# A fifth block of each down projection as seven products, and the plain rest token by token

## The chip, the cores and the metric

The kernel runs on one core of one Trainium2 chip. The metric is the device time of one execution in microseconds (us); the median of repeated runs counts. Engine names in the profile: PE is TensorE's matmul stream, PEld its weight loads, DVE is VectorE, ACT is ScalarE, POOL is GpSimd, and SP is SyncE, whose queue issues most of the loads.

## The reference, cut to what matters

Two transformer blocks run over 512 tokens of width 1024 in float32. The first block has two feed-forward stages, ffn1 and ffn2, of width 2816, and the change touches their second matmul (the down projection by `w_down`, 2816 x 1024) and what follows it:

```python
def _swiglu(xn, w_gate, w_up, w_down):
    return (jax.nn.silu(xn @ w_gate) * (xn @ w_up)) @ w_down
...
f = _swiglu(_rmsnorm(h, ffn1_pre_g[i]), ffn1_w_gate[i], ffn1_w_up[i], ffn1_w_down[i])
h = h + 0.5 * _rmsnorm(f, ffn1_post_g[i])
```

The `_rmsnorm` behind the projection needs the sum of squares of a token over all 1024 columns of f. Behind ffn1 comes a token mixer, behind ffn2 a gated embedding; both begin with another `_rmsnorm` of h and a matmul by a 1024-row weight.

## The kernel before, in words

**Exact products from pairs.** Each float32 operand is split into a high part and a rest of the reduced type that TensorE takes at full rate. ACT writes the high part (`whi`, `xh`, `hid_hi`, `mixh`), DVE subtracts it from the original and writes the rest (`wlo`, `xl`, `hid_lo`, `mixl`). A product is three matmuls: high x high, high x rest, rest x high. The weights come in units of 2 x 128 rows by 512 columns (512 KB). A unit lies in one of four slots (`SLOTS`); unit n may be loaded, or written by ACT, only when the matmuls of unit n-4 have read that slot. SP issues the loads in the order of the units, ACT (`split_hi`) and DVE (`split_lo`) split them in the same order, up to two units (`AHEAD`) ahead of where they stand in their own program. All engines run programs written out by hand; each does its work strictly in that order and waits on counters of the others.

**The feed-forward stage.** Eleven tiles g = 0 to 10 of 256 hidden columns are made one after the other. A tile takes four units of 24 matmuls; its gate and up halves build up in four PSUM banks `G[0..3]`. DVE's and ACT's `behind(g)` then scales them, applies silu, multiplies, and splits the result.

**The down projection.** The 22 hidden k-tiles of 128 rows are taken in two ways. The first `FAST` = 4 blocks of four k-tiles (tiles g = 2q and 2q+1 make block q) go by Strassen's scheme in Winograd's form: seven products P1 to P7 of sums and differences of halves stand for eight half-sized products. Each product is a `step` of 12 matmuls and one weight unit, slipped between the units of the tiles behind (`step_behind`). The left sums are DVE's (`mixr`, then pieces a, b and s of `mixh`/`mixl`); the right sums are made in memory by POOL's accumulating DMAs (`chain`, `pair_sum`). The steps write four banks `X[0..3]`, P1, P6, P7 and P4 into X[0:2], P5, P3 and P2 into X[2:4], and `gather` adds a bank to the accumulator f (token-major, `ft(i, c)`: token block i of 128, column half c of 512). P1 of the next block may overwrite X[0:2] only after P4's banks were gathered. The other six k-tiles (`HT`, tiles 8 to 10) are a plain matmul ("dn", column half c = 0, then c = 1, four token blocks each).

**The crossing to the next stage.** `evict(c, i)` (DVE) adds bank G[i] to f; ACT squares it with a sum (`square_f`), takes a square root over both halves (`root_f`), DVE inverts it (`factor_f`), and both engines scale f (`norm_f`, half c = 0 by ACT, c = 1 by DVE). PE transposes f (`turn_f`, half 0 for token blocks 0 and 1, half 1 for 2 and 3) into the X banks; DVE adds it to h (`add`), ACT and DVE split the new h (`take`, `lo`) into the operand of the next stage. In the kernel before, the c = 0 half is evicted and squared while PE works on c = 1, and the last 12 matmuls of each token block at c = 1 stand together, with `turn_f` half 0 before the last six. `cross` is the order of this work on ACT and on DVE; in it each engine also splits units of the next stage.

Of the kernel before, what the change touches and what calls it, by code (L numbers as in the profile page):

```python
# [12 lines left out]
T = 512  # L13
D = 1024
# [106 lines left out]
def two_blocks(nc, A, out):  # L121
    ctx = ExitStack()
    with ctx:
# [67 lines left out]
        chain = [at(f"chain{i}", [128, 1024], F32, o) for i, o in enumerate((sq_o, vnt_o))]  # L191
        hid_hi = at("hid_hi", [128, 6, T], F32R, ah_o)
        hid_lo = at("hid_lo", [128, 6, T], F32R, ah_o + 12288)
        pemb_hi = at("pemb_hi", [128, 2, T], F32R, m_o)
# [124 lines left out]

        def ffn_units(name, wg, wu, wd):  # L320
            for g in range(11):
                c = g * 256
                unit_nos[name, "gu", g] = []
                for u in range(4):
                    unit_nos[name, "gu", g].append(len(units))
                    units.append((plain(wg, [(c, c + 256)])(2 * u, 2) + [
                        (p0, p1, k, m, 256, w, src) for p0, p1, k, m, o, w, src in plain(wu, [(c, c + 256)])(2 * u, 2)], 2, 512))
                    if u == 3:
                        end_of[len(units) - 1] = ((name, "gu", g), 3)
                    if step_behind(g, u):  # L330
                        q, product = step_behind(g, u)
                        n = len(units)
                        step_unit[name, q, product] = n
                        end_of[n] = ((name, "fast", q, product), 1)
                        if product in ("P2", "P3"):
                            units.append(([(0, 128, 0, 2, 0, 512, down_block(name, q, 1, product == "P3"))], 2, 512))
                        else:
                            made[n] = (name, q, product)
                            units.append((None, 2, 512))
                plan[name, "gu", g] = (unit_nos[name, "gu", g][0], KD, 512)  # L340
            for c in range(2):
                add_units((name, "dn", c), plain(wd, [(c * 512, c * 512 + 512)], FAST * 512), 22 - 4 * FAST, 512, 3)

# [109 lines left out]
        PT = {"p": tiles_of(pemb_hi, pemb_lo, "p", 2), "p2": tiles_of(bh, bl, "p2", 2, 4)}  # L453
        HT = {name: tiles_of(hid_hi, hid_lo, name, 6) for name in ("ffn1", "ffn2")}

# [79 lines left out]
        def ft(i, c):  # L535

            return ftok[:, i, c * 512:(c + 1) * 512]
# [19 lines left out]
        def added_last(name, c, i):  # L557

            return freed(name, FAST - 1, (("P2", "P3"), ("P4", "P7"))[i // 2][c], i % 2)

# [15 lines left out]
        def tensor(pe):  # L576
# [148 lines left out]
            def ffn(name, x, post, hooks, pumps=(), head=False):  # L725
                for g in range(11):
                    steps = {(2 * u, 3): lambda of=step_behind(g, u): step(name, *of) for u in range(4) if step_behind(g, u)}
                    gemm((name, "gu", g), x, 4, order=[0, 2, 1, 3], pumps=pumps if g else (), hooks=steps if g else hooks,
                         head=head and g == 0, by_k=name == "ffn1" and g == 0)
                    g_free[:] = [[(scaled, (name, g, m))] for m in range(4)]  # L730
                for c in range(2):
                    gemm((name, "dn", c), HT[name], 4, by_token=True, tail=c == 1, hooks=tail_hooks(post, 2) if c else None)
                    g_free[:] = [[(f_scaled, (name, 1, c, i))] for i in range(4)]

            def step(name, q, product):

                banks = X[0:2] if product in ("P1", "P6", "P7", "P4") else X[2:4]
                held = {"P6": (q, "P1"), "P7": (q, "P6"), "P4": (q, "P7"), "P3": (q, "P5"), "P2": (q, "P3"), "P1": (q - 1, "P4"),
                        "P5": (q - 1, "P2")}[product]
# [3 lines left out]
                for j in range(2):  # L743
# [4 lines left out]
                    for t in range(2):  # L748
                        if j == 0 and held[0] >= 0:
# [472 lines left out]
        def scalar(act):  # L1222
# [33 lines left out]
            def root_f(st, i, bias=None):  # L1256

                act.wait_ge(squared, (st, 1, i))
                if bias is None:
                    act.wait_ge(scaled, (st, "bias"))  # L1260
                act.activation(rpost[:, i:i + 1], ss1[:, i:i + 1], ACT.Sqrt, bias=bias0[:, i:i + 1] if bias is None else bias,
# [85 lines left out]
            def ffn(name, post, pre, gain, head, hooks, pumps=(), first=0):  # L1347
# [42 lines left out]
                for g in range(1, 11):  # L1390
                    for u in range(4):
# [12 lines left out]
                        elif u == 3:  # L1404
                            behind(g, n + 1)
                for c in range(2):
                    along((name, "dn", c), 4, ahead, leave=c)
                    if c:
                        sqrt_soon()
                        break  # L1410
                    for i in range(4):
                        act.wait_ge(f_scaled, (name, 1, c, i))
                        square_f(post, c, i)

                def factor(i):
                    act.wait_ge(f_scaled, (name, 1, 1, i))
                    square_f(post, 1, i)
                    root_f(post, i)
                cross(post, pre, gain, head, factor)


# [430 lines left out]
        def vector(dve):  # L1852
# [60 lines left out]
            def cross(st, pre, post_gain, gain, head, evict):  # L1913
# [3 lines left out]
                first = plan[head][0]  # L1917
                if st != "p4":
                    dve.wait_ge(squared, (st, 0, 3))
# [132 lines left out]
            def ffn(name, st, post, pre, gains, head, hooks, pumps=(), first=0):  # L2052
                def evict(c, i):
                    dve.wait_ge(acc_done, ((name, "dn", c), i))
                    dve.wait_ge(*added_last(name, c, i))
                    dve.tensor_tensor(ft(i, c), G[i][:, :], ft(i, c), ALU.add).then_inc(*f_scaled.event((name, 1, c, i)))

# [67 lines left out]
                for g in range(1, 11):  # L2125
                    for u in range(4):
# [12 lines left out]
                        elif u == 3:  # L2139
                            behind(g, n + 1)  # L2140
                for c in range(2):
                    along((name, "dn", c), 4, ahead, leave=c)
                    if c == 0:
                        for i in range(4):
                            evict(0, i)
                cross(post, pre, *gains, head, lambda i: evict(1, i))

# [860 lines left out]
```

## Time and profile before

| | us |
|---|---|
| median of 3 runs | 1532.97 (1532.94 to 1533.69) |
| the profiled execution | 1533.72 |
| its span from first to last instruction | 1532.0 |
| PE busy | 1521.8 (99%) |
| DVE busy | 898.2 (59%) |
| ACT busy | 632.4 (41%) |
| POOL busy | 130.7 (9%) |

The profiled execution is 0.75 us above the median. About 1.7 us of its time lies outside the span. Matmul records overlap: a 512-column matmul is recorded with 0.39 us, but follows the one before it by 0.227 us (12 in 2.72 us), and this spacing is what one costs. The 7686 matmuls fill the span almost wholly.

### The profile page before, as it was taken

Reading aid. Unit: us, or ns where it says so; the run is one execution under the profiler, and the core shown is the slowest. Engines: PE = TensorE matmul, PEld = TensorE weight load, DVE = VectorE, ACT = ScalarE, POOL = GpSimd, SP = SyncE. Lnnn points to the kernel's source line nnn. Section 1 sums busy time; section 2 is a strip of 40 time slices with the busy share of each in tenths; the row PEclk is TensorE's granted clock in tenths of the full one; section 3 lists DMA queues with packets and bytes.
Section 4 is the critical chain, followed back from the end, with each engine's and each line's share of the span. In section 5 each row is a group of like instructions: output and inputs, shape, how many; then the busy total and the mean of one; then the engine's idle time right before and its main releaser. Section 6 shows DMA issues by size and latency. Waiting matters only on the chain.

```text
span 1532.0 us, 19180 instructions
## 1 busy us (share of the span) xinstructions
PE 1521.8 (99%) x7686; PEld 1259.4 (82%) x7686; DVE 898.2 (59%) x1439; ACT 632.4 (41%) x992; POOL 130.7 (9%) x150
## 2 busy tenths in 40 slices
PE   9999999999999999999999999999999999999998
PEld 7888888888888888888888888888888877777886
DVE  6556655657546633434855665565747465767645
ACT  6343333336433333323634433333655441544345
POOL 1101001001013400100100100100100010001100
PEclk9999999999999999999999999999999999999999
DMA  5556355432332322323245636533222452212322
GB/s 180 125 145 167 115 152 131 111 102 85 95 93 87 96 83 83 96 96 110 83 124 144 145 111 151 130 112 102 88 78 87 96 115 54 52 47 56 124 83 96
DMA packets 132441, 161.91 MB, mean 106 GB/s; under 512 B 19288, under 2 KB 87008, under 8 KB 132352
## 3 DMA queue, kind: packets, MB, share of 16 engines
q1 hardware_dynamic: 122080, 138.56, 29.8%
q0 software_dynamic: 10272, 22.12, 7.9%
q8 instruction: 61, 1.00, 0.3%
q14 instruction: 28, 0.23, 0.1%
HBM read 158.56 MB, written 2.10 MB: 105 GB/s over the span
## 4 chain that ended last, share of the span: by engine, by line
PE 96%; DVE 2%; ACT 2%; issue 0%; DMA 0%; POOL 0%; POOLq 0%; ACTq 0%; DVEq 0%
PE G L58 77%; PE X L58 16%; PE X L61 2%; PE G L61 1%; ACT sq_t L64 0%; DVE prb L76 0%; ACT prb L64 0%; ACT whi L64 0%; DMA raw<-in_w_in_dram 0%; DVE wlo L70 0%; DVE xl L73 0%; DVE ptr L67 0%; DVE f L70 0%; ACT xh L64 0%; DVE tmp_t L76 0%
## 5 line engine op out<-in xcount | busy, mean ns | idle before, releaser
L70 DVE TENSOR_TENSOR wlo<-raw,whi 128x1024 fp32r<-128x1024 f32 (+3 forms) x245 | 294.8, 1206 | 351.4 <-ACT whi L64 351.0
L58 PE MATMUL G<-xh,whi 128*128 128x512 f32 (+1 forms) x1168 | 455.2, 391 | 0.0
L58 PE MATMUL G<-xl,whi 128*128 128x512 f32 (+1 forms) x1168 | 449.8, 387 | 0.4 <-DVE xl L73 0.4
L58 PE MATMUL G<-xh,wlo 128*128 128x512 f32 (+1 forms) x1168 | 449.5, 387 | 0.4 <-DVE wlo L70 0.4
L64 ACT ACTIVATE whi<-raw 128x1024 fp32r<-128x1024 f32 (+3 forms) x245 | 251.6, 1030 | 404.9 <-DMA raw<-in_ffn_w_up_dram 189.3
L58 PEld LDWEIGHTS G<-xl,whi 128*128 128x128 f32 x1168 | 219.3, 188 | 45.6 <-DVE xl L73 0.8
L58 PEld LDWEIGHTS G<-xh,whi 128*128 128x128 f32 x1168 | 219.2, 188 | 43.8 <-issue 0.8
L58 PEld LDWEIGHTS G<-xh,wlo 128*128 128x128 f32 x1168 | 219.5, 188 | 43.4 <-DVE wlo L70 0.9
L58 PE MATMUL G<-whi,xh 128*128 128x512 f32 (+2 forms) x256 | 96.9, 378 | 0.0
L58 PE MATMUL G<-whi,xl 128*128 128x512 f32 (+2 forms) x256 | 95.2, 372 | 0.3 <-DVE xl L73 0.3
L58 PE MATMUL G<-wlo,xh 128*128 128x512 f32 (+2 forms) x256 | 94.7, 370 | 0.0
L58 PE MATMUL X<-whi,mixh 128*128 128x512 f32 x224 | 87.1, 389 | 0.0
L58 PE MATMUL X<-wlo,mixh 128*128 128x512 f32 x224 | 87.1, 389 | 0.0
L58 PE MATMUL X<-whi,mixl 128*128 128x512 f32 x224 | 87.1, 389 | 0.0
L64 ACT ACTIVATE act_t<-act_t 128x512 f32<-128x512 f32 x70 | 44.0, 632 | 90.8 <-DVE act_t L70 90.8
L70 DVE TENSOR_TENSOR wlo<-chain,whi 128x1024 fp32r<-128x1024 f32 x32 | 39.1, 1221 | 50.0 <-ACT whi L64 50.0
L103 POOL DMA_DIRECT2D chain<-in_ffn_w_down_dram x24 | 28.6, 1193 | 416.5 <-DVE wlo L70 416.5
L64 ACT ACTIVATE whi<-chain 128x1024 fp32r<-128x1024 f32 x32 | 33.7, 1053 | 69.0 <-DMA chain<-in_ffn_w_down_dram 63.0
L70 DVE TENSOR_TENSOR f<-f,X 128x512 f32<-128x512 f32 x96 | 61.3, 680 | 0.0
L70 DVE TENSOR_TENSOR act_t<-G,rpre 128x512 f32<-128x512 f32 x68 | 46.4, 685 | 18.3 <-PE G L58 18.0
L58 PEld LDWEIGHTS G<-whi,xl 128*128 128x128 f32 x256 | 48.1, 188 | 8.7 <-DVE xl L73 0.8
L58 PEld LDWEIGHTS G<-whi,xh 128*128 128x128 f32 x256 | 48.1, 188 | 8.3 <-issue 0.9
(301 smaller groups left out, 2131.1 us busy)
## 6 DMA issues: line engine op xcount, KB each, us to landing
raw<-in_w_in_dram SPq DMA_DIRECT2D x55, 512.0 KB, 3.7
raw<-in_ffn_w_gate_dram SPq DMA_DIRECT2D x88, 256.0 KB, 2.9
raw<-in_ffn_w_up_dram SPq DMA_DIRECT2D x88, 256.0 KB, 3.1
raw<-in_ffn_w_down_dram SPq DMA_DIRECT2D x28, 512.0 KB, 3.7
chain<-in_ffn_w_down_dram POOLq DMA_DIRECT2D x24, 512.0 KB, 5.8
raw<-in_w_in_dram SPq DMA_DIRECT2D x12, 384.0 KB, 3.2
chain<-in_ffn_w_down_dram SPq DMA_DIRECT2D x8, 512.0 KB, 4.9
pair_sum<-in_ffn_w_down_dram SPq DMA_DIRECT2D x8, 512.0 KB, 4.8
```

Of the source, the lines that this page charges most:

```text
L58: return self.e.matmul(out, lhs, rhs, start=start, stop=stop, skip_group_check=onto) if self.e else Idle()
L61: return self.e.transpose(*a) if self.e else Idle()
L64: return self.e.activation(*a, **kw) if self.e else Idle()
L70: return self.e.tensor_tensor(*a) if self.e else Idle()
L103: return self.e.dma_start(out, src, accum_op=ALU.add) if self.e else Idle()
```

## The change: what it does

`FAST` becomes 5, so 20 of the 22 k-tiles go as products and one tile (g = 10, two k-tiles) stays plain. Steps P1, P5, P6 and P7 of the fifth block (q = 4) stand behind the four units of tile 10; P3, P2 and P4 (`LAST_STEPS`) follow behind the tile. P2 of this block writes G[0:2], and P3 stays in X[2:4]: the plain products of token blocks 0 and 1 are added onto these banks in PSUM, so neither P2 nor P3 is gathered. The plain part then goes token block by token block, both column halves each (`down_last`), six matmuls per half, and `turn_f` half 0 stands before the last six. `evict`, the squares and the sums become one order by token block (`square_token`, `token`), with an own bias for each block's square root.

```diff
-        FAST = 4
+        FAST = 5
+        LAST_STEPS = ("P3", "P2", "P4")
         def step_behind(g, u):
+            if g == 10:
+                return 4, ("P1", "P5", "P6", "P7")[u]
             k = 4 * (g % 2) + u
-            return (g // 2 - 1, PRODUCTS[k - 1]) if 2 <= g < 2 + 2 * FAST and k else None
+            return (g // 2 - 1, PRODUCTS[k - 1]) if 2 <= g and k else None
...
-                for c in range(2):
-                    gemm((name, "dn", c), HT[name], 4, by_token=True, tail=c == 1, hooks=tail_hooks(post, 2) if c else None)
-                    g_free[:] = [[(f_scaled, (name, 1, c, i))] for i in range(4)]
+                for product in LAST_STEPS:
+                    step(name, FAST - 1, product)
+                for i in range(4):
+                    for c in range(2):
+                        if i == 3 and c:
+                            for t in range(2):
+                                pe.wait_ge(*freed(name, FAST - 1, "P4", t))
+                            turn_f(post, 0)
+                        down_last(name, i, c)
+            def down_last(name, i, c):
+
+                bank = G[2 * (i - 2) + c] if i > 1 else X[2 + i] if c else G[i]
+                n = plan[name, "dn", c][0]
+                if i == 2:
+                    pe.wait_ge(f_scaled, (name, 1, 0, c))
+                elif i == 3:
+                    pe.wait_ge(scaled, (name, 10, 2 + c))
+                pe.wait_ge(w_lo, n)
+                for kk in range(2):
+                    hi, lo, key = HT[name][kk]
+                    pe.wait_ge(x_hi, key)
+                    pe.wait_ge(x_lo, key)
+                    wv = [w[:, kk * 512:(kk + 1) * 512] for w in parts_of(n)]
+                    for wi, xv in ((0, hi), (1, hi), (0, lo)):
+                        t = pe.matmul(bank[:, :], xv[:, i * 128:(i + 1) * 128], wv[wi],
+                                      i > 1 and not kk and not wi and xv is hi, kk == 1 and xv is lo, i < 2)
+                t.then_inc(*acc_done.event(((name, "dn", c), i)))
...  (ACT)
+                def factor(i):
+                    if i > 1:
+                        square_token(0, i)
+                    square_token(1, i)
+                    root_f(post, i)
+                    if i == 0:
+                        square_token(0, 1)
+
+                act.wait_ge(w_lo, step_unit[name, FAST - 1, "P4"])
+                square_token(0, 0)
+                ahead(plan[name, "dn", 0][0])
                 cross(post, pre, gain, head, factor)
...  (DVE)
+                ahead(step_unit[name, FAST - 1, "P3"])
+                gather(*stepped)
+                ahead(step_unit[name, FAST - 1, "P2"])
+                ahead(step_unit[name, FAST - 1, "P4"])
+                gather(FAST - 1, "P4")
+                evict(0, 0)
+                ahead(plan[name, "dn", 0][0])
+
+                def token(i):
+                    if i == 2:
+                        evict(0, 2)
+                    evict(1, i)
+                    if i == 0:
+                        evict(0, 1)
+                    if i == 2:
+                        evict(0, 3)
+                    dve.wait_ge(squared, (post, 0, i))
+                    dve.tensor_scalar(bias0[:, i:i + 1], ss0[:, i:i + 1], 1.0 / D, EPS, ALU.mult,
+                                      ALU.add).then_inc(*scaled.event((post, "bias", i)))
+                cross(post, pre, *gains, head, token)
```

What stands on DVE at the end of ffn1, from the split of the plain part's weights to the scaling of token block 0; f is the accumulator, `post` holds the sums and factors of the norm. Before:

```order
L70 TENSOR_TENSOR f_56<-G3,f_56 128x512 [waits f_scaled,acc_done]
L70 TENSOR_TENSOR wlo_58<-raw_57,whi_59 128x1024 [waits w_hi] x2
L76 TENSOR_SCALAR post_82<-post_82 128x4 [waits squared]
L70 TENSOR_TENSOR f_56<-G0,f_56 128x512 [waits acc_done]
L85 RECIPROCAL post_82<-post_82 128x1 [waits rooted]
L76 TENSOR_SCALAR f_56<-f_56,post_82 128x512 [waits r_done]
L70 TENSOR_TENSOR f_56<-G1,f_56 128x512 [waits acc_done]
L70 TENSOR_TENSOR wlo_58<-raw_57,whi_59 128x1024 [waits w_hi]
```

And now:

```order
L70 TENSOR_TENSOR wlo_58<-raw_57,whi_59 128x1024 [waits w_hi] x2
L70 TENSOR_TENSOR f_56<-f_56,X0 128x512 [waits acc_done]
L70 TENSOR_TENSOR f_56<-f_56,X1 128x512 [waits acc_done]
L70 TENSOR_TENSOR f_56<-G0,f_56 128x512 [waits acc_done]
L70 TENSOR_TENSOR wlo_58<-raw_57,whi_59 128x1024 [waits w_hi]
L70 TENSOR_TENSOR f_56<-X2,f_56 128x512 [waits f_scaled,acc_done]
L70 TENSOR_TENSOR f_56<-G1,f_56 128x512 [waits acc_done]
L76 TENSOR_SCALAR post_82<-post_82 128x1 [waits squared]
L85 RECIPROCAL post_82<-post_82 128x1 [waits rooted]
L76 TENSOR_SCALAR f_56<-f_56,post_82 128x512 [waits r_done]
L70 TENSOR_TENSOR f_56<-X3,f_56 128x512 [waits f_scaled,acc_done]
```

The split of the next stage's first unit (the single `wlo` row) now stands between the two evictions of token block 0, and the evictions of the c = 0 half, which stood ahead of this piece, stand in it.

What stands on ACT at the same place, from the table load for the square root on; `sq_t,post<-f` is a square with its sum, `post<-post` the square root, `f<-f,post` the scaling. Before:

```order
L64 ACT_TABLE_LOAD
L64 ACTIVATE lnr_80<-eps_75 128x1
L64 ACTIVATE sq_t_62,post_82<-f_56 128x512 [waits squared,f_scaled]
L64 ACTIVATE post_82<-post_82 128x1 [waits scaled,squared]
L64 ACTIVATE f_56<-f_56,post_82 128x512 [waits r_done]
L64 ACTIVATE whi_59<-raw_57 128x1024 [waits unit_read,raw_in3]
```

And now:

```order
L64 ACT_TABLE_LOAD
L64 ACTIVATE lnr_80<-eps_75 128x1
L64 ACTIVATE sq_t_62,post_82<-f_56 128x512 [waits f_scaled,w_lo]
L64 ACTIVATE whi_59<-raw_57 128x1024 [waits acc_done,raw_in1]
L64 ACTIVATE sq_t_62,post_82<-f_56 128x512 [waits f_scaled]
L64 ACTIVATE post_82<-post_82 128x1 [waits scaled,squared]
L64 ACTIVATE sq_t_62,post_82<-f_56 128x512 [waits f_scaled]
L64 ACTIVATE f_56<-f_56,post_82 128x512 [waits r_done]
L64 ACTIVATE whi_59<-raw_57 128x1024 [waits acc_done,raw_in2]
```

Two squares of the c = 0 half and the split of the first unit have moved in between the table load and the scaling of block 0.

What stands on DVE behind tile 9 of ffn1, from the rest of left piece a to the gathering of the fourth block's P4 out of X0 and X1:

```order
L70 TENSOR_TENSOR mixl0_95<-tmp_t_61,mixh0_93 128x256 [waits x_hi]
L70 TENSOR_TENSOR wlo_58<-raw_57,whi_59 128x1024 [waits w_hi]
L70 TENSOR_TENSOR mixl0_95<-tmp_t_61,mixh0_93 128x512 [waits x_hi]
L70 TENSOR_TENSOR mixl0_95<-mixr_97,mixh0_93 128x1024 [waits x_hi]
L70 TENSOR_TENSOR f_56<-f_56,X0 128x512 [waits acc_done]
L70 TENSOR_TENSOR f_56<-f_56,X1 128x512 [waits acc_done]
```

This is the order that stood behind tiles 1, 3, 5 and 7 before; behind tile 9 there were only the two rests of `hid_lo`, a split and the gathering. PE's step P1 of the block, which waits for these last two rows, stands behind one unit of tile 10, and stood behind two units of tiles 2, 4, 6 and 8.

## Rows read from the trace of the kernel before

**Rows 1.** The page: busy time of PE, and the chain that ended last by engine

```profile
PE 1521.8 (99%) x7686; PEld 1259.4 (82%) x7686; DVE 898.2 (59%) x1439; ACT 632.4 (41%) x992; POOL 130.7 (9%) x150
PE 96%; DVE 2%; ACT 2%; issue 0%; DMA 0%; POOL 0%; POOLq 0%; ACTq 0%; DVEq 0%
```

**Rows 2.** The chain in order of time: start, us, engine, tile, line, count

```profile
241.56 2.72 PE X L58 x12
...
255.16 2.72 PE X L58 x12
...
306.84 53.05 PE G L58 x234
...
969.12 2.72 PE X L58 x12
```

**Rows 3.** Timeline, DVE behind tile 7 of ffn1, then of ffn2: start, us

```profile
240.68 1.22 DVE L70 TENSOR_TENSOR wlo<-raw,whi 128x1024 fp32r<-128x1024 f32 x1 [0.33 <-ACT whi L64]
241.83 0.68 DVE L70 TENSOR_TENSOR act_t<-G,rpre 128x512 f32<-128x512 f32 x1
...
250.22 1.27 DVE L70 TENSOR_TENSOR f<-f,X 128x512 f32<-128x512 f32 x2
...
968.25 1.23 DVE L70 TENSOR_TENSOR wlo<-raw,whi 128x1024 fp32r<-128x1024 f32 x1 [0.17 <-ACT whi L64]
...
977.79 1.27 DVE L70 TENSOR_TENSOR f<-f,X 128x512 f32<-128x512 f32 x2
```

**Rows 4.** Timeline, one weight unit from SP's issue through ACT to DVE

```profile
266.07 0.37 SPq L100 DMA_DIRECT2D raw<-in_ffn_w_down_dram  x1
...
269.90 1.06 ACT L64 ACTIVATE whi<-raw 128x1024 fp32r<-128x1024 f32 x1 [1.91 <-DMA raw<-in_ffn_w_down_dram]
...
271.00 1.22 DVE L70 TENSOR_TENSOR wlo<-raw,whi 128x1024 fp32r<-128x1024 f32 x1 [0.55 <-ACT whi L64]
```

**Rows 5.** Timeline, DVE in the crossing behind ffn1

```profile
353.12 0.69 DVE L70 TENSOR_TENSOR f<-G,f 128x512 f32<-128x512 f32 x1 [2.04 <-PE G L58]
354.92 0.17 DVE L85 RECIPROCAL post<-post 128x1 f32<-128x1 f32 x1 [1.12 <-ACT post L64]
355.12 0.49 DVE L76 TENSOR_SCALAR f<-f,post 128x512 f32<-128x512 f32 x1
...
356.83 1.23 DVE L70 TENSOR_TENSOR wlo<-raw,whi 128x1024 fp32r<-128x1024 f32 x1 [0.30 <-ACT whi L64]
...
360.36 0.87 DVE L73 SCALAR_TENSOR_TENSOR h<-X,half,h 128x256 f32<-128x256 f32 x2 [1.11 <-PE X L61]
...
364.00 0.87 DVE L73 SCALAR_TENSOR_TENSOR xl<-h,cols,xh 128x256 fp32r<-128x256 f32 x2
```

**Rows 6.** Timeline, ACT in the same crossing

```profile
353.84 0.63 ACT L64 ACTIVATE sq_t<-f 128x512 f32<-128x512 f32 x1 [2.59 <-DVE f L70]
...
354.60 0.30 ACT L64 ACTIVATE post<-post 128x1 f32<-128x1 f32 x1
...
355.75 1.04 ACT L64 ACTIVATE whi<-raw 128x1024 fp32r<-128x1024 f32 x1
...
358.16 0.73 ACT L64 ACTIVATE f<-f,post 128x512 f32<-128x512 f32 x1 [0.43 <-DVE post L85]
...
360.88 0.91 ACT L64 ACTIVATE xh<-h,cols 128x256 fp32r<-128x256 f32 x2 [0.55 <-DVE h L73]
```

**Rows 7.** Timeline, PE in the same crossing

```profile
359.49 0.40 PE L58 MATMUL G<-whi,hid_lo 128*128 128x512 f32 x1
359.73 1.91 PE L61 MATMUL X<-ident,f 128*128 128x128 f32 x16
...
364.67 0.40 PE L58 MATMUL G<-whi,xl 128*128 128x512 f32 x1
```

**Rows 8.** Issues of accumulating DMAs: KB each, median us to landing

```profile
chain<-in_ffn_w_down_dram POOLq DMA_DIRECT2D x24, 512.0 KB, 5.8
```

**Rows 9.** A stretch behind the last matmul: busy time of each engine, granted clock

```profile
1526.00:1529.00 3.00, 0.00 (x0) 0.00 (x0) 1.98 (x6) 2.49 (x8) 0.00 (x0) 1.00 0.01 1
```

More of the change, by code:

```diff
@@ L320, in ffn_units, with add_step @@
         def ffn_units(name, wg, wu, wd):
+            def add_step(q, product):
+                n = len(units)
+                step_unit[name, q, product] = n
+                end_of[n] = ((name, "fast", q, product), 1)
+                if product in ("P2", "P3"):
+                    units.append(([(0, 128, 0, 2, 0, 512, down_block(name, q, 1, product == "P3"))], 2, 512))
+                else:
+                    made[n] = (name, q, product)
+                    units.append((None, 2, 512))
             for g in range(11):
@@ L330, in ffn_units @@
                     if step_behind(g, u):
[L331 to L339, printed above, removed]
+                        add_step(*step_behind(g, u))
                 plan[name, "gu", g] = (unit_nos[name, "gu", g][0], KD, 512)
+            for product in LAST_STEPS:
+                add_step(FAST - 1, product)
             for c in range(2):
@@ L453, in two_blocks @@
         PT = {"p": tiles_of(pemb_hi, pemb_lo, "p", 2), "p2": tiles_of(bh, bl, "p2", 2, 4)}
-        HT = {name: tiles_of(hid_hi, hid_lo, name, 6) for name in ("ffn1", "ffn2")}
+        HT = {name: tiles_of(hid_hi, hid_lo, name, 2) for name in ("ffn1", "ffn2")}
         def along(group, tiles, ahead, background=None, pumps=(), hooks=None, leave=0):
@@ L748, in step @@
                     for t in range(2):
-                        if j == 0 and held[0] >= 0:
+                        if j == 0 and plain_bank:
+                            pe.wait_ge(scaled, (name, 10, t))
+                        elif j == 0 and held[0] >= 0:
                             pe.wait_ge(*freed(name, *held, t))
@@ L1259, in root_f @@
                 if bias is None:
-                    act.wait_ge(scaled, (st, "bias"))
+                    act.wait_ge(scaled, (st, "bias") if st == "p2" else (st, "bias", i))
                 act.activation(rpost[:, i:i + 1], ss1[:, i:i + 1], ACT.Sqrt, bias=bias0[:, i:i + 1] if bias is None else bias,
@@ L1405, in ffn, with square_token @@
                             behind(g, n + 1)
[L1406 to L1413, printed above, removed]
+                for product in LAST_STEPS:
+                    ahead(step_unit[name, FAST - 1, product])
+                sqrt_soon()
+                def square_token(c, i):
+                    act.wait_ge(f_scaled, (name, 1, c, i))
+                    if i:
+                        act.wait_ge(squared, (post, c, i - 1))
+                    act.activation(sqs[c], ft(i, c), ACT.Square,
+                                   accum_out=(ss1 if c else ss0)[:, i:i + 1]).then_inc(*squared.event((post, c, i)))
                 def factor(i):
-                    act.wait_ge(f_scaled, (name, 1, 1, i))
-                    square_f(post, 1, i)
+                    if i > 1:
+                        square_token(0, i)
+                    square_token(1, i)
                     root_f(post, i)
+                    if i == 0:
[3 more added lines that the diff above has]
+                ahead(plan[name, "dn", 0][0])
                 cross(post, pre, gain, head, factor)
@@ L1917, in cross @@
                 first = plan[head][0]
[L1918 removed]
+                if st == "p2":
                     dve.wait_ge(squared, (st, 0, 3))
@@ L2055, in evict @@
                     dve.wait_ge(*added_last(name, c, i))
-                    dve.tensor_tensor(ft(i, c), G[i][:, :], ft(i, c), ALU.add).then_inc(*f_scaled.event((name, 1, c, i)))
+                    bank = G[2 * (i - 2) + c] if i > 1 else X[2 + i] if c else G[i]
+                    dve.tensor_tensor(ft(i, c), bank[:, :], ft(i, c), ALU.add).then_inc(*f_scaled.event((name, 1, c, i)))
                 def gate(g):
@@ L2140, in ffn @@
                             behind(g, n + 1)
[L2141 to L2146, printed above, removed]
+                ahead(step_unit[name, FAST - 1, "P3"])
[17 more added lines that the diff above has]
+                cross(post, pre, *gains, head, token)
             def start_lo(k):
```

11 lines of the change are left out of this document (8 added, 3 removed).

## The prediction

> **What bounds the kernel now.** I read the page first: PE is busy for 1521.8 of 1532.0 us and carries 96% of the chain that ended last [rows 1]. So a matmul taken out is worth its spacing, provided that nothing else then makes PE wait. Next I read the chain in order of time around the down projections. A step is 12 matmuls in 2.72 us, and the plain projection with the last tile runs 53.05 us for 234 matmuls [rows 2]: 0.227 us each in both, with no gap. Whatever stands around PE there is covered today, so every gap that the change opens is a loss in full. Last I read the timelines of DVE, ACT and PE at the three places where the order changes: behind an odd tile [rows 3], at a weight unit's way from SP's issue to DVE [rows 4], and in the crossing to the next stage [rows 5 to 7]. There PE starts the transposes at 359.73, 0.24 us after its last matmul, while ACT's scaling of token block 1, for which they wait, ended at 358.16 + 0.73 = 358.89. The cover that is left today is 0.8 us.
>
> **What the change removes.** A block of four k-tiles takes 4 x 2 x 4 x 3 = 96 plain matmuls, and 7 x 12 = 84 as products. Twelve matmuls go per stage, 24 in all: 24 x 0.227 = 5.44 us [rows 2]. Four evictions per stage are saved as P2 and P3 stay in PSUM; they are DVE's and not on the path.
>
> **What it adds off the path.** The fifth block's left sums and splits fall on tiles 8 and 9, where DVE and ACT do what they do behind tiles 0 to 7 today, and PE shows no gap there. The right sums follow the same accumulating DMAs, 5.8 us to land [rows 8]; between P1, P5 and P6 lie 8.16 us of PE each, and between P6 and P4 there are 24 + 36 matmuls, 13.6 us. I put them at nothing; uncovered, each would cost at most what 5.8 us exceeds its distance.
>
> **First stall: P1 behind tile 10's first unit.** P1 overwrites X0 and X1, which hold the last block's P4 until DVE has gathered them. Today P1 stands 2.72 + 10.88 us behind the tile's end (241.56 to 255.16 [rows 2]), and the gathering begins at 250.22, its first half ending 0.68 later at 250.90 [rows 3]; it never shows. Now P1 stands behind one unit, due at 241.56 + 8.16 = 249.72. The gathering comes after a chain of DVE work without a gap from 241.83 on. That chain may begin 0.33 sooner, since the split before it is P1's own, of finished sums, and need not wait for a load as at 240.68. So 250.57 against 249.72, 0.85 late; PE would have issued some 0.17 before the earlier matmul's recorded end (spacing 0.24, duration 0.40 [rows 7]) and needs about 0.05 for the signal: 1.05 us. In ffn2: 977.79 + 0.68 - 0.17 = 978.30 against 969.12 + 8.16 = 977.28 [rows 2, 3]: 1.02 + 0.2 = 1.2. Bounds per stage: 0.4, if DVE gains all of that 0.33 twice, and 1.4, if nothing. I take 1.05 and 1.2.
>
> **Second stall: the first transposes.** I walk the new order in us from the end of tile 10's matmuls, when P7 starts. PE needs 10.88 for P7, P3, P2 and P4, and 1.36 for each half of a token block: block 0 ends at 13.6, block 1 at 16.3, block 2 at 19.0, and the transposes can issue at 20.2. The other side starts with a load. The last weight unit lies in P3's slot, read at 5.44; from issue to ACT's split passes 269.90 - 266.07 = 3.83, the split takes 1.06, DVE's rest 1.2 [rows 4]: DVE ends at 11.6. It gathers P4 (two adds, 0.6 apart) to 12.7 and evicts half 0 of block 0 to 13.4 (0.69 [rows 5]). ACT squares it and only then, 0.63 later, splits the next stage's first unit, 14.1 to 15.1 (as 355.75 follows 355.12, 1.04 long [rows 6]); DVE, which stands at that unit, ends its rest at 16.35 and only now evicts half 1 of block 0 and half 0 of block 1, to 17.6. Square, 0.76 later the root (353.84 to 354.60), 0.32 later the inverse (354.92): 17.0, 17.8, 18.1 [rows 5, 6]. ACT squares half 0 of block 1 before it scales block 0 (to 19.3), splits a second unit to 20.3, squares half 1 of block 1 and takes its root at 21.0; DVE's rest of that unit runs to 21.55, as at 356.83, so the inverse comes at 21.5 and the scaling of block 1 ends at 22.4. The transposes start at 22.45 and not at 20.2: 2.2 us. It can't be under 1.8, since block 0's own matmuls end at 12.24 and the same chain hangs on them; were the last load to take 5.8, as an accumulating one does [rows 8], it would be about 4.
>
> **Third stall: the next stage's third k-tile.** Its rest is needed 364.67 - 359.73 = 4.94 us after the transposes start [rows 7], so at 27.4. DVE must first evict three pieces where one stood (22.1 to 24.0) and make a bias; its adds to h start at 24.1, 1.65 after the transposes began, where today it is 360.36 - 359.73 = 0.63 [rows 5, 7]. ACT has two squares and a root until 24.5 before its first split of h (two in 0.91 [rows 6]). Then, with adds and rests 0.4 apart [rows 5], DVE meets the bias of block 3, which waits for a square that ACT comes to at 27.4 and ends at 28.15 after its scaling; the rest of k-tile 2 stands behind it and ends at 28.8. That is 1.4 late. Bounds: 0.7 if that square comes earlier by one operation of ACT, and 2.1 if later by one. The second half of the transposes comes 0.6 after its scaling and shows nothing.
>
> **The sum.** 1.05 + 1.2 + 2 x 2.2 + 2 x 1.4 = 9.4 us of new waits against 5.44 saved: 4.0 slower. In the profiled execution 1533.72 + 4.0 = 1537.7; the median shown lies 0.75 lower, so 1537.0. By the low ends (0.8 + 3.6 + 1.4 = 5.8) the change costs 0.4, by the high ones without the late load (2.8 + 5.2 + 4.2 = 12.2; 2.6 for the second) 6.8.
>
> **The rivals.** *The saved matmuls show.* DVE and ACT are busy for 59% and 41% only, and if the crossing's extra work fits into their gaps, PE runs on: 1532.97 - 5.44 = 1527.5; if only the first stall or half of the others stays, some 1530. It decides where the waits of a stage sum to less than 1.2 us, for then over 3.07 us are left. Against it speaks that the second stall alone has a floor of 1.8, fixed by PE's own matmuls and a chain of operations that all have rows; for it, that I may have mistaken where an engine really waits. *A draw.* The waits come out a quarter shorter than worked out, 7.0, or the third or the first vanishes: 1533 to 1535.5. *The loads are late.* After tile 10 four units of 512 KB are asked for 2.72 us apart; today a plain unit has 24 matmuls. If each takes 5.8 us, the second stall grows by 2 us per stage: 1541.
>
> *The clock falls.* PE would stand for 2.2 us and then transpose for 1.7 without a matmul. Had it to run at 1.2 GHz afterwards, the 24 matmuls behind, 5.44 us, would take 10.9: 11 us more in both stages, 1548. But behind the last matmul the granted clock was 1.00 in 3 us in which PE had nothing to do [rows 9]. The Trainium skill ("TensorE: Matmul & The Clock Gate", section "HAM oscillation — how this bites in real kernels") says that a PE that waits between bursts is put back to the lower clock and starts the next burst cold, which speaks against this change; the trace's idle stretch does not show it at such a length.
>
> **How the numbers follow.** Forecast (waits of 7.5 to 11.5 us, 1535 to 1539): 0.55. Draw: 0.24. The saved matmuls show: 0.10. Late loads: 0.08. The clock: 0.03. About 0.2%, 3.07 us, is what a measurement of this kernel can tell from no change: slower begins at 1536.0, faster ends at 1529.9. Three quarters of the forecast and both late cases lie above: 0.53. Faster: 0.11. The rest, 0.36, is the same. The range 1531.0 to 1541.0 leaves out the gain at its full size, the worst loads and the clock; the forecast's own range is 1535 to 1539.
>
> **What would show it.** PE should have 24 matmuls fewer and three kinds of gaps per stage: about 1 us before P1 of the fifth block, ended by DVE's add of X0 to f; about 2.2 us before the first transposes, ended by ACT's scaling of f; about 1.4 us inside the next stage's first 12 matmuls, ended by DVE's `xl`. Right is the walk if DVE's rest of the next stage's first unit ends some 16 us after tile 10. I am wrong if the gap before the transposes is under 1 us, if the last plain unit is split much before 11 us, or if PE waits at a product for a right sum.

## The result and the profile after

The changed kernel takes 1537.91 us (median of 8 runs, 1536.85 to 1538.05), the kernel before 1533.62 in the same session (8 runs, 1532.85 to 1534.02). The ratio is 1.0028, with a 95% interval of 1.0018 to 1.0039: slower by 4.3 us. The profiled execution took 1538.04 us, with a span of 1536.3.

The page of the changed kernel, the lines that answer to [rows 1], and the granted clock in 40 slices:

```profile
PE 1518.4 (99%) x7662; PEld 1254.2 (82%) x7662; DVE 925.1 (60%) x1491; ACT 640.9 (42%) x1002; POOL 140.1 (9%) x158
PEclk9999999999999999999999999999999999999999
PE 90%; DVE 4%; ACT 3%; DMA 1%; issue 1%; SPq 0%; POOL 0%; DVEq 0%; ACTq 0%; POOLq 0%
```

The 24 matmuls are gone and PE is busy for 3.4 us less, yet the span is 4.3 longer, and PE's part of the chain that ended last fell from 96% to 90%. PE now waits for DVE and ACT. Over the whole changed kernel three kinds of its waits have grown, with total, count and longest:

```profile
PE X L61 <- ACT f L64: 3.3, 3, 1.6
PE G L58 <- DVE xl L73: 2.9, 4, 1.2
PE X L58 <- DVE f L70: 2.4, 3, 1.1
```

The same view of the kernel before has 0.2 us in the first of these groups, 0.6 in the second, and the third does not occur; its other groups are much the same in both. The timeline of PE in the changed kernel shows where the new ones lie: four in ffn1 and three in ffn2, each with the row that is late and, for those of ffn1, the one before it.

```profile
311.76 0.39 PE L58 MATMUL G<-xl,whi 128*128 128x512 f32 x1
313.19 0.47 PE L58 MATMUL X<-whi,mixh 128*128 128x512 f32 x1 [1.05 <-DVE f L70]
...
345.71 0.39 PE L58 MATMUL G<-whi,mixl 128*128 128x512 f32 x1
346.42 0.47 PE L58 MATMUL X<-whi,mixh 128*128 128x512 f32 x1 [0.32 <-DVE f L70]
...
358.75 0.27 PE L61 MATMUL X<-ident,f 128*128 128x128 f32 x1
360.51 1.86 PE L61 MATMUL X<-ident,f 128*128 128x128 f32 x15 [1.49 <-ACT f L64]
...
365.18 0.39 PE L58 MATMUL G<-wlo,xh 128*128 128x512 f32 x1
366.73 0.50 PE L58 MATMUL G<-whi,xl 128*128 128x512 f32 x1 [1.16 <-DVE xl L73]
...
1043.09 0.47 PE L58 MATMUL X<-whi,mixh 128*128 128x512 f32 x1 [1.08 <-DVE f L70]
...
1090.21 1.86 PE L61 MATMUL X<-ident,f 128*128 128x128 f32 x15 [1.61 <-ACT f L64]
...
1096.43 0.50 PE L58 MATMUL G<-whi,xl 128*128 128x512 f32 x1 [1.17 <-DVE xl L73]
```

(For the first transposes the row before is the first of the 16; it is the second, of token block 1, that is late.) The time in brackets is idle time behind the recorded end of the matmul before. What a gap costs is start against due start: P1 was due 0.227 after 311.76, at 311.99, and came at 313.19, 1.20 late. Worked out so, in us (the bank is 1085.46 behind 1085.11, too short a gap for the views):

| wait | predicted, ffn1 and ffn2 | ffn1 | ffn2 |
|---|---|---|---|
| P1 of the fifth block | 1.05, 1.2 | 1.20 | 1.24 |
| P4 of the fifth block | none | 0.48 | none |
| a bank of the plain part | none | none | 0.12 |
| first transposes | 2.2 each | 1.65 | 1.77 |
| rest of k-tile 2 | 1.4 each | 1.32 | 1.33 |

These sum to 9.1 us. The first matmul behind a gap is followed 0.06 to 0.11 later than the spacing (0.31 between 313.19 and 313.50), some 0.7 over the eight gaps: 9.8 in all. Less the 5.44 saved, that is 4.4, against 4.3 measured.

The timeline of DVE in the changed kernel, from the gathering of P7 to the scaling of token block 1:

```profile
342.89 1.29 DVE L70 TENSOR_TENSOR hid_lo<-tmp_t,hid_hi 128x512 fp32r<-128x512 f32 x2
344.45 1.23 DVE L70 TENSOR_TENSOR wlo<-chain,whi 128x1024 fp32r<-128x1024 f32 x1 [0.26 <-ACT whi L64]
345.59 1.28 DVE L70 TENSOR_TENSOR f<-f,X 128x512 f32<-128x512 f32 x2
...
348.18 1.23 DVE L70 TENSOR_TENSOR wlo<-raw,whi 128x1024 fp32r<-128x1024 f32 x1 [0.17 <-ACT whi L64]
349.32 1.28 DVE L70 TENSOR_TENSOR f<-f,X 128x512 f32<-128x512 f32 x2
350.79 0.69 DVE L70 TENSOR_TENSOR f<-G,f 128x512 f32<-128x512 f32 x1 [0.20 <-PE G L58]
353.28 1.23 DVE L70 TENSOR_TENSOR wlo<-raw,whi 128x1024 fp32r<-128x1024 f32 x1 [1.80 <-ACT whi L64]
354.43 0.68 DVE L70 TENSOR_TENSOR f<-X,f 128x512 f32<-128x512 f32 x1
```

And ACT at the same place, up to the scaling for which the transposes wait:

```profile
351.58 0.63 ACT L64 ACTIVATE sq_t<-f 128x512 f32<-128x512 f32 x1 [1.92 <-DVE f L70]
352.11 0.19 ACT L64 ACTIVATION_READ_ACCUMULATOR sq_t<-f 128x1 f32 x1
352.20 1.04 ACT L64 ACTIVATE whi<-raw 128x1024 fp32r<-128x1024 f32 x1
355.14 0.63 ACT L64 ACTIVATE sq_t<-f 128x512 f32<-128x512 f32 x1 [1.89 <-DVE f L70]
...
359.74 0.72 ACT L64 ACTIVATE f<-f,post 128x512 f32<-128x512 f32 x1 [0.43 <-DVE post L85]
```

The two pieces are to be read together. ACT stands idle for 1.92 us ahead of its first square, because DVE has not evicted block 0 yet. Only then does it split the next stage's unit (352.20). DVE stands idle for 1.80 ahead of the rest of that unit, and the eviction of the second half of block 0, whose last matmul started at 351.72 and was recorded as done by 352.11, stands behind it at 354.43. Each engine is idle for about half of this stretch, and each waits for the other once.

### The profile page after: what moved, and what is told of

Read it like the earlier page. It is cut to its first block, busy times and chain, and to the rows that moved or that the text cites. A ratio compares the mean times of both kernels' runs of the same rounds, so it can differ in the third digit from the quotient of the medians.

```text
span 1536.3 us, 19236 instructions
## 1 busy us (share of the span) xinstructions
PE 1518.4 (99%) x7662; PEld 1254.2 (82%) x7662; DVE 925.1 (60%) x1491; ACT 640.9 (42%) x1002; POOL 140.1 (9%) x158
## 4 chain that ended last, share of the span: by engine, by line
PE 90%; DVE 4%; ACT 3%; DMA 1%; issue 1%; SPq 0%; POOL 0%; DVEq 0%; ACTq 0%; POOLq 0%
PE G L58 71%; PE X L58 17%; PE X L61 2%; DVE wlo L70 1%; ACT sq_t L64 1%; ACT whi L64 1%; DVE f L70 1%; PE G L61 1%; DMA raw<-in_ffn_w_down_dram 1%; DVE tmp_t L70 0%; DMA raw<-in_ffn_w_up_dram 0%; DVE prb L76 0%; ACT xh L64 0%; DVE mixl L70 0%; ACT f L64 0%
## 5 line engine op out<-in xcount | busy, mean ns | idle before, releaser
L70 DVE TENSOR_TENSOR wlo<-raw,whi 128x1024 fp32r<-128x1024 f32 (+3 forms) x241 | 290.0, 1207 | 335.7 <-ACT whi L64 335.3
L58 PE MATMUL X<-whi,mixh 128*128 128x512 f32 x272 | 106.1, 390 | 2.4 <-DVE f L70 2.4
L58 PE MATMUL X<-wlo,mixh 128*128 128x512 f32 x272 | 105.8, 389 | 0.0
L58 PE MATMUL X<-whi,mixl 128*128 128x512 f32 x272 | 105.8, 389 | 0.0
L70 DVE TENSOR_TENSOR wlo<-chain,whi 128x1024 fp32r<-128x1024 f32 x40 | 48.9, 1223 | 59.4 <-ACT whi L64 59.4
L103 POOL DMA_DIRECT2D chain<-in_ffn_w_down_dram x30 | 35.8, 1193 | 508.9 <-DVE wlo L70 508.9
L64 ACT ACTIVATE whi<-chain 128x1024 fp32r<-128x1024 f32 x40 | 42.1, 1052 | 85.0 <-DMA chain<-in_ffn_w_down_dram 85.0
L70 DVE TENSOR_TENSOR f<-f,X 128x512 f32<-128x512 f32 x116 | 74.1, 681 | 0.0
L58 PEld LDWEIGHTS X<-whi,mixh 128*128 128x128 f32 x272 | 51.0, 188 | 14.1 <-issue 2.9
L58 PEld LDWEIGHTS X<-whi,mixl 128*128 128x128 f32 x272 | 51.1, 188 | 10.6
L58 PEld LDWEIGHTS X<-wlo,mixh 128*128 128x128 f32 x272 | 51.1, 188 | 10.5
```

Source lines behind the costliest of these rows:

```text
L58: return self.e.matmul(out, lhs, rhs, start=start, stop=stop, skip_group_check=onto) if self.e else Idle()
L64: return self.e.activation(*a, **kw) if self.e else Idle()
L70: return self.e.tensor_tensor(*a) if self.e else Idle()
L103: return self.e.dma_start(out, src, accum_op=ALU.add) if self.e else Idle()
```

## The experiments

Eight kernels ran, all on the changed kernel. The first four shared a chip, on which the kernel before took 1533.56 us (33 runs), and so did the other four (before 1533.58, 24 runs). Waits are called by the table above.

**First transposes: a split ahead of a square.** On ACT the split of the next stage's first unit goes ahead of the square for which ACT waits.

```diff
+                ahead(plan[name, "dn", 0][0])
                 act.wait_ge(w_lo, step_unit[name, FAST - 1, "P4"])
                 square_token(0, 0)
-                ahead(plan[name, "dn", 0][0])
```

> ACT splits the next stage's first unit before it squares half 0 of token block 0, instead of behind that square; nothing else moves. By the theory (the second wait hangs on the chain eviction, square, split, rest, next eviction) DVE's rest of that unit ends about 1.9 us sooner, the 1.65 and 1.77 us before the first transposes vanish, the third wait (1.3) shrinks by a quarter: 3.7 us less than the changed kernel in both stages, some 1534.2 us. By the rival (DVE and ACT simply have too much to do in the crossing, and a wait that is taken away comes back at the next place) the transposes start sooner but the waits behind them grow by as much: under 1 us less, 1537 or more.

It took 1534.1 us, ratio 1.0004 (0.9995 to 1.0013): 3.8 less than the changed kernel. Its view of waits has the first transposes' wait back at the level of the kernel before. The rest of k-tile 2 and P1 wait as they did; the wait at P4 in ffn1 (0.32 in the changed kernel) is gone too:

```profile
PE G L58 <- DVE xl L73: 2.9, 4, 1.2
PE X L58 <- DVE f L70: 2.1, 2, 1.1
...
PE X L61 <- ACT f L64: 0.2, 1, 0.2
```

So the wait at the first transposes, 3.4 us in both stages, comes from the order of two instructions on ACT, not from the load or from too much work. P4's 0.5, which is in the 3.8 as well, is not this move's, as said below. The rest of k-tile 2 kept its wait, since everything behind the transposes moved with them.

**P1: a gathering ahead of the other left pieces.** On DVE behind tile 9, P4's banks are gathered right behind left piece a.

```diff
                         left_lo(g, "a")
+                        if g == 2 * FAST - 1:
+                            gather(FAST - 2, "P4")
                         ahead(then)
...
                                 behind(g, n + 2)
+                                if g == 2 * FAST - 1:
+                                    stepped = None
```

> Behind tile 9 DVE gathers the fourth block's P4 right after the rest of left piece a, ahead of a weight split and of pieces b and s; nothing else moves. By the theory (P1 waits only for these two adds, 1.20 and 1.24 us) the gap before P1 of the fifth block vanishes and the pieces behind, later by 1.2 us, are still in time for P5: 2.4 us less than the changed kernel, some 1535.5. By the rival (P1 waits for something that ends at the same time, or P5 then waits for piece s) it stays at 1537.5 or more.

It took 1535.83 us, ratio 1.0016 (1.0007 to 1.0024), 2.1 less than the changed kernel. The two add rows of f moved from 312.37 to 309.31, and P1 has no gap in either stage. Not all of it is gain: in ffn2 PE now comes sooner to P7 and P4 and is late there by 0.30 and 0.54 us, where the changed kernel had nothing.

```profile
1073.58 0.47 PE L58 MATMUL X<-whi,mixh 128*128 128x512 f32 x1 [0.38 <-DVE f L70]
```

**Rest of k-tile 2: rests ahead of the bias.** In both crossings DVE makes the rests of k-tiles 2 and 3 around the scaling of block 2, ahead of block 3's eviction and bias, instead of behind them.

```diff
-                if st == "p2":
+                if st != "p4":
                     lo(2, 0)
                 norm_f(st, 2)
-                if st == "p2":
+                if st != "p4":
                     lo(3, 0)
...
-                if st != "p2":
+                if st == "p4":
                     lo(2, 0)
                     lo(3, 0)
```

> In the crossing DVE makes the rests of k-tiles 2 and 3 of the next operand around the scaling of token block 2, ahead of the last eviction and of the last bias, in the order that the middle crossing of the kernel has already; nothing else moves. If the third wait (1.32 and 1.33 us) is worth its length: 2.6 us less than the changed kernel, 1535.3. By my walk the rests then come in time, but the last eviction comes 0.9 us later, so the scaling of token block 3 ends after PE has reached the second transposes, and a wait of 0.8 us per stage stands there: 1 us less, some 1536.9.

It took 1536.6 us, ratio 1.0021 (1.0012 to 1.0029): 1.3 less, half of what the wait was worth. The timeline of PE in ffn1 says where the other half is. The first row is the wait that stayed, the second is new:

```profile
360.16 1.86 PE L61 MATMUL X<-ident,f 128*128 128x128 f32 x15 [1.60 <-ACT f L64]
...
368.34 0.98 PE L61 MATMUL X<-ident,f 128*128 128x128 f32 x7 [0.67 <-ACT f L64]
```

Block 3's eviction now stands behind two rests, its scaling comes later, and the second half of the transposes waits for it. The wait was moved on, as the expectation had it, and shrank. The 1.3 itself is loose: the interval overlaps that of the changed kernel (1.0018 to 1.0039), and the 0.5 at P4 in ffn1 is gone in this run too, which is not this move's.

**All three.**

> The three reorderings together. By the theory the gains add up, since each takes away a wait at a place of its own: 3.7 + 2.4 + 0.9 = 7 us less than the changed kernel, 1530.9, which is 2.7 us below the kernel before and about half of the 5.44 us that the 24 matmuls are worth; what is left is one wait of 0.5 us at the second transposes and the late loads behind P4 of the fifth block (0.5 us in ffn1). By the rival (work of DVE and ACT is the limit) the sum is clearly less than that of the single ones, 1534 or more.

It took 1531.71 us, ratio 0.9989 (0.9981 to 0.9998): 6.2 less than the changed kernel, and now below the kernel before. Single gains of 3.8, 2.1 and 1.3 sum to 7.2. What PE still waits for is of two kinds in each stage:

```profile
345.07 0.47 PE L58 MATMUL X<-whi,mixh 128*128 128x512 f32 x1 [0.25 <-DVE f L70]
...
365.83 0.98 PE L61 MATMUL X<-ident,f 128*128 128x128 f32 x7 [0.65 <-ACT f L64]
...
1072.09 0.47 PE L58 MATMUL X<-whi,mixh 128*128 128x512 f32 x1 [0.52 <-DVE f L70]
...
1092.86 0.98 PE L61 MATMUL X<-ident,f 128*128 128x128 f32 x7 [0.65 <-ACT f L64]
```

The second transposes' wait (365.83, 1092.86) is not the missing 1.0, for the third move alone had it already. P4's is: the runs of the first and the third move have no wait there, that of the second next to none in ffn1, so each single gain holds the 0.5 that P4 costs the changed kernel in ffn1. With all three it is back, 0.41 late in ffn1 and 0.68 in ffn2.

**The two that are left.** The next two kernels start from all three moves. One evicts block 3's second half ahead of a rest and of the scaling of block 2, so that this rest comes ahead of the scaling too; the bias of block 3 stays where it was:

```diff
                     lo(2, 0)
+                if st in ("p1", "p3"):
+                    evict(3, (1,))
+                if st != "p4":
+                    lo(3, 0)
                 norm_f(st, 2)
-                if st != "p4":
-                    lo(3, 0)
-                if st == "p4":
+                if st in ("p1", "p3"):
+                    evict(3, ())
+                elif st == "p4":
...
```

> The three moves together, and on DVE, in the crossings behind both feed-forward stages, the eviction of token block 3's second half stands right behind the rest of k-tile 2 of the next stage, ahead of the rest of k-tile 3 and the scaling of block 2 (only the bias of block 3 stays behind them). In the run of the three moves PE waits 0.65 us in each stage at the second half of the transposes for ACT's scaling of block 3; that eviction began at 363.06 behind two other operations, ACT stood 0.54 us waiting for it, and the square, the root, the inverse and the scaling follow in a chain. Theory: the eviction begins some 0.9 sooner, ACT's square follows the one before it without its wait of 0.54, and the scaling ends 0.65 sooner: the wait at the second transposes goes, with the restart of PE some 0.7 us per stage, 1.4 in all, so 1530.3. Rival: the second transposes are held by something else that is ready no sooner (the square of the first half of block 3, or ACT's own order); then the time stays at 1531.7.

It took 1530.77 us, ratio 0.9984 (0.9975 to 0.9993). The wait at the second transposes is gone in both stages; the gain is 0.9 where 1.4 was expected. The two profiled executions lie 1.6 apart (1530.39 against 1531.96). In the new profile no transposes behind ffn1 or ffn2 have a listed wait; what is listed there is P4 in ffn2, 0.37 us.

The other puts DVE's gathering of P7 and the split of P4's unit ahead of the rests of `hid_lo`:

```diff
                     else:
+                        if g == 10:
+                            gather(FAST - 1, "P7")
+                            ahead(step_unit[name, FAST - 1, "P3"])
                         for p in range(2):
                             operand(HT[name], 2 * (g - 2 * FAST) + p, tmps[2 * (g % 2) + p])
...
-                ahead(step_unit[name, FAST - 1, "P3"])
-                gather(*stepped)
```

> The three moves together, and on DVE, behind tile 10, the gathering of the fifth block's P7 and the split of P4's unit stand ahead of the two rests of hid_lo instead of behind them. Theory: P4's first matmul, due at 344.66 and issued at 345.07 in the run of the three moves because DVE's split of P4's unit (343.10, 1.23) stood ahead of the add of X0, finds X0 free and its unit split at 344.33; the wait at P4 goes in both stages (0.25 and 0.52 idle, late by 0.4 and 0.7). The rests of hid_lo, which PE needs only 3.3 us later, take the place in DVE's order. How much of the 1.1 us shows is open: in that run the first transposes already wait a little (16 in 2.07 where 1.66 was seen without a wait), so I expect 0.7 and a time of 1531.0. Rival: the lateness at P4 is given back in full at the transposes, as their chain does not begin sooner: 1531.5 to 1531.7.

It took 1530.99 us, ratio 0.9983 (0.9974 to 0.9992), 0.7 less than all three, as expected. P4 has no gap any more. Its profile shows another one, at P7 in both stages, of 0.45 and 0.46 us:

```profile
336.78 0.47 PE L58 MATMUL X<-whi,mixh 128*128 128x512 f32 x1 [0.45 <-DVE f L70]
```

In ffn1 this place lies ahead of the edit. What is late is a load: ACT's split of P3's unit there began at 333.72 behind 6.96 us of waiting for it, and at 332.96 behind 6.40 with all three moves. So in the profiled execution the loads took back most of what the move gave at P4, and that the median came out at the expected 0.7 is partly luck. The expectation also compares two different measures: 2.07 is the recorded length of 16 transposes, which is 1.91 in the kernel before [rows 7], and 1.66 is from their start to the next matmul; they waited about 0.17.

**Five moves together.**

> Both of the other two moves on top of the three. Theory: they act at different places and add up, 1.4 + 0.7 = 2.1 us below the three moves, 1529.6, against 1528.1 that 24 matmuls fewer would give with no new wait at all. It would be faster than the kernel before by 4 us. Rival: one of the two only moves the wait to the other's place; then 1530.3 or above.

It took 1529.53 us (1529.27 to 1529.97), ratio 0.9975 (0.9965 to 0.9985): 4.1 us faster than the kernel before and 8.4 faster than the changed one. Its page, and what is left at the first transposes of ffn1; in ffn2 PE still waits 0.38 us at P7 (1062.16):

```profile
PE 1517.3 (99%) x7662; PEld 1253.8 (82%) x7662; DVE 924.3 (60%) x1491; ACT 640.8 (42%) x1002; POOL 140.4 (9%) x158
PE 94%; ACT 2%; DVE 2%; DMA 1%; issue 0%; POOL 0%; POOLq 0%; ACTq 0%
```

```profile
356.38 0.27 PE L61 MATMUL X<-ident,f 128*128 128x128 f32 x1
356.86 1.86 PE L61 MATMUL X<-ident,f 128*128 128x128 f32 x15 [0.21 <-ACT f L64]
```

Of the 5.44 us, 4.1 are in the time. DVE and ACT do the same work as in the changed kernel (924.3 and 640.8 us against 925.1 and 640.9); only its order differs.

**A longer wait, for the clock.** The changed kernel with five squares more on ACT ahead of the scaling of block 1, in both crossings.

```diff
                 factor(1)
+                if st in ("p1", "p3"):
+                    for k in range(5):
+                        act.wait_ge(squared, (st, 1, 1) if not k else (st, "more", k - 1))
+                        act.activation(sqs[0], ft(1, 0), ACT.Square).then_inc(*squared.event((st, "more", k)))
+                    act.wait_ge(squared, (st, "more", 4))
                 norm_f(st, 1)
```

> The changed kernel with five more squares of one half of token block 1 on ACT (into scratch that nothing reads) in each of the two crossings, right ahead of the scaling of block 1 for which the first transposes wait: more work, the same output. It asks where the rival of the falling clock begins. PE's wait of 1.5 us before the transposes grows by 5 x some 0.7 = 3.5 us in each stage, to about 5. If the granted clock stays, the time is that of the changed kernel plus 7.0: 1544.9, with the granted clock at 1.00 behind the waits. If a wait of 5 us is enough for the clock to fall, the 24 matmuls behind it and more run at half speed: at least 5.4 us more in each stage, 1556 or above, and the clock shows it.

It took 1545.38 us, ratio 1.0078 (1.0065 to 1.0091). By the time alone this is "the clock stays", 1544.9. The trace says otherwise. Its windows around the wait in ffn1: the stretch, busy time of PE, PEld, DVE, ACT and POOL, then granted clock, DMA share and GB/s.

```profile
359.00:361.00 2.00, 0.00 (x0) 0.00 (x0) 1.96 (x5) 1.91 (x5) 0.00 (x0) 1.00 0.67 160
361.50:363.00 1.50, 0.00 (x0) 0.00 (x0) 0.28 (x1) 1.44 (x4) 0.00 (x0) 0.50 0.04 12
363.00:366.00 3.00, 2.96 (x14) 2.97 (x15) 2.06 (x7) 2.42 (x8) 0.00 (x0) 0.50 0.03 5
366.00:367.50 1.50, 1.50 (x6) 1.29 (x5) 1.10 (x3) 1.50 (x4) 0.00 (x0) 0.50 0.00 0
368.00:372.00 4.00, 4.00 (x19) 3.29 (x18) 3.33 (x10) 2.39 (x7) 0.00 (x0) 1.00 0.42 131
```

And PE there, with the first four matmuls from 366.15 on and the fifth at 368.00:

```profile
363.04 3.46 PE L61 MATMUL X<-ident,f 128*128 128x128 f32 x15 [4.39 <-ACT f L64]
366.15 0.78 PE L58 MATMUL G<-whi,hid_hi 128*128 128x512 f32 x1
...
368.00 0.40 PE L58 MATMUL G<-wlo,hid_hi 128*128 128x512 f32 x1
```

While PE idles the granted clock goes from 1.00 to 0.50, the lower of its two levels, 1.2 GHz. The 15 transposes are recorded with 3.46 us instead of 1.86, from their start to the next matmul 3.11 instead of 1.61, and four matmuls behind them take 1.85 (366.15 to 368.00) instead of 1.01 (362.12 to 363.13); then the clock is 1.00 again. In ffn1 the wait grew by 2.9 (4.39 against 1.49) and not by 3.5, the low clock cost 1.50 + 0.84 = 2.3, and the wait for the rest of k-tile 2, 1.4 with its restart, is gone, since DVE had the time to make it: 3.8. From the first transpose to the second half of the transposes it is 14.21 us (358.38 to 372.59) against 10.39 in the changed kernel (358.75 to 369.14), the same 3.8, and 7.5 over both stages in the whole time. Three errors of the expectation cancelled.

## Why the prediction was right, step by step

**The sum, and the luck in it.** The change costs 4.3 us where 4.0 was forecast; the median lies 0.9 above the 1537.0, 0.65 of it because the kernel before took 1533.62 here and not 1532.97. The three kinds of waits are there, each where it was put and for the cause given. That the sum is so close is partly luck: the second stall came 1.0 us short over both stages, and the wait at P4, the one at a bank and the restarts behind the gaps, for which the prediction has no term, add 1.3.

**The saved matmuls and the side work.** 24 matmuls went, and nothing waits at a product for a right sum. With the five moves 4.1 of the 5.44 us show in the time. The missing 1.3 is no more than what PE still loses at these places of the two stages, 1.8 counted as in the table with the restarts, so the matmuls are worth their spacing as put, within the width of that interval.

**First stall.** Right in place, cause and size: 1.20 and 1.24 against 1.05 and 1.2, by the row `[1.05 <-DVE f L70]`, and gone when DVE gathers sooner. Both lie in the bounds given.

**Second stall.** The walk holds to 0.2 us. In ffn1, with the end of tile 10's matmuls at 337.94, the last plain unit is split at 349.41, 11.5 later (11.6 predicted), the rest of the next stage's first unit ends at 354.51, 16.6 later (16.35), the scaling of block 1 ends at 360.46, 22.5 later (22.4), and the transposes start at 22.6 (22.45). The other end was not where the prediction put it: PE came to the transposes later than 20.2, as it had been held before, by 0.48 at P4 in ffn1 and by 0.12 at a bank of the plain part in ffn2, with the restarts behind these gaps; and one transpose, 0.11, goes ahead of the one that waits, which the walk left out. In ffn1 DVE's eviction of block 0 then waited for PE (350.79, 0.20 idle), which is the case of the floor given, 1.8; in ffn2 it had no such wait. The term was 1.65 and 1.77 and not 2.2, both a little under a floor that had that transpose missing. In the run of the third move, without the wait at P4, it is 1.76 in ffn1, so 1.8 is nearer to its size than 2.2 in any case. With the wait at P4, ffn1 lost 2.13.

**P4 was overlooked.** The prediction has no term for the gathering of P7, which must free X[0:2] ahead of P4. In the changed kernel it begins at 345.59, behind two rests of `hid_lo` and the split of P4's unit. Whether it shows depends on the loads of P3's and P2's units: with the first move alone, where this part of the program is unchanged, ACT split them 0.6 to 0.7 sooner (333.57 and 336.17 against 334.18 and 336.88), the gathering began at 344.88, and P4 came on time at 346.02. The run of the third move, unchanged there too, has P4 on time as well. The split of P2's unit in the changed kernel waited for its load, a link of 4.33 us in the chain of the changed kernel:

```profile
332.53 4.33 DMA raw<-in_ffn_w_down_dram
```

That is 0.5 more than the 3.83 taken from [rows 4]. So the rival of the late loads was there in small: 0.5 us in one stage, not 2.

**Third stall.** Right: 1.32 and 1.33 against 1.4. The bias of block 3 is the instruction in front, at 366.13 behind 0.42 us of waiting for a square, and the rests follow. The move that takes the rests out of its way gains at most 1.3, not 2.7, as the second transposes wait next.

**The other rivals.** *The saved matmuls show* needed waits of less than 1.2 us in a stage; they are 4.65 and 4.46. DVE and ACT are idle for 40% and 58% of the span, but in the crossing they wait for each other in turn. *The clock* stayed at 1.00 in the changed kernel through waits of 1.49 and 1.61 us; in the run with the longer wait it fell. Of the two rows below the first is the changed kernel in ffn1, the second the kernel before in the 3 us right behind [rows 9]:

```profile
359.00:360.50 1.50, 0.02 (x1) 0.00 (x0) 1.47 (x4) 1.02 (x2) 0.00 (x0) 1.00 0.40 64
1529.00:1532.00 3.00, 0.00 (x0) 0.00 (x0) 0.00 (x0) 0.00 (x0) 0.00 (x0) 0.51 0.47 175
```

The argument from [rows 9] stopped too soon: PE had no more work, and in the next 3 us of the same trace the clock was down at its lower level. So [rows 9] could not rule this rival out. The Trainium skill ("TensorE: Matmul & The Clock Gate", section "HAM oscillation — how this bites in real kernels") says that a PE that waits between bursts starts the next one at the lower clock; the run with 4.39 us of waiting agrees, the changed kernel does not show it. The price was put too high, though: 2.3 us were measured in ffn1, where the prediction had all 24 matmuls behind the transposes at half speed, 5.44 us, and left out the transposes themselves.

## What to carry to other kernels

Where one engine carries 96% of the chain, a saving on it is worth its full size only if every handover that it shortens still has cover. Walk each engine's program in its written order from a common point and look for an instruction that waits, or that nobody needs yet, ahead of work that PE waits for: here three such places in each stage cost 8.5 us, and five moves in the order, with not one instruction taken away, turned a loss of 4.3 us into a gain of 4.1. A wait that is removed is worth the distance to the next one, so ask at each move who waits next. And a time that agrees with a theory doesn't prove it: read the trace of that run too.

## What the runs showed of the hardware that was not expected

In the run with the longer wait the granted clock fell to 1.2 GHz in the middle of a wait of 4.39 us and was back at 2.4 from 368.0 on, in the midst of matmuls. The mean clock of that execution is 0.995, and the slices of its page show 9 in all 40 places: only a window as narrow as the wait itself shows the fall.

The same loads, asked for from 329.81 on in the changed kernel and from 329.90 on with the first move, were split by ACT 0.6 to 0.7 us apart (334.18 and 336.88 against 333.57 and 336.17), though the two programs don't differ ahead of them; PE waited 0.48 us at P4 in the one and not at all in the other.
